# Issuing each 512-column weight product of TensorE as two of 256 columns

### What does this kernel compute?

```python
D_MODEL = 1024; SEQ = 256; D_FF = 2816

def swiglu(x, w_gate, w_up, w_down):
    return (jax.nn.silu(x @ w_gate) * (x @ w_up)) @ w_down

def dsa_mixer(x, ...):
    h = x @ w_in                      # 1024 -> 648
    q = (c_q @ w_uq); q_idx = (c_q @ w_iq)
    ...
    return out @ w_o

def hgrn2_mixer(x, lb, w_in, g_norm, w_o):
    h = x @ w_in                      # 1024 -> 4096
    ...

def second_block(x, ...):
    qkv = (y @ w_qkv[i])              # 1024 -> 3072
    ...
    h = h + conv_ffn(y, w_up[i], conv_w[i], conv_b[i], w_down[i])
```

### What was edited?

In `products`, each of the three matmuls is issued as two neighbouring ones of 256 columns when the product has more than 256 columns. Both have the same stationary rows; the first writes the left half of the bank, the second the right half. The order is low rows (left, right), high rows by low weights (left, right), high rows by high weights (left, right). Only the very first matmul of a group opens the bank (`start`), and both of the last pair carry `stop`. The unit of 136 columns is issued as before.

```diff
--- before.py
+++ after.py
@@ -1540,9 +1540,14 @@
 
                 xh, xl = (xhi if xh is None else xh), (xlo if xl is None else xl)
                 rows = slice(r * P, (r + 1) * P)
-                mm(dst, xl[:, k, rows], whi[:, slot, cols], start=first, stop=False)
-                mm(dst, xh[:, k, rows], wlo[:, slot, cols], start=False, stop=False)
-                return mm(dst, xh[:, k, rows], whi[:, slot, cols], start=False, stop=last_)
+                n_ = cols.stop - cols.start
+                parts = [(dst, cols)] if n_ <= 256 else \
+                    [(dst[:, a:a + 256], slice(cols.start + a, cols.start + a + 256)) for a in (0, 256)]
+                for lhs, rhs, opens, ends_ in ((xl, whi, first, False), (xh, wlo, False, False), (xh, whi, False, last_)):
+                    for j, (d_, c_) in enumerate(parts):
+                        ins = mm(d_, lhs[:, k, rows], rhs[:, slot, c_], start=opens and j == 0, stop=ends_,
+                                 skip_group_check=True)
+                return ins
 
             def turn_and_up(u, bank, name, rows, ready):
```

### Where does the old version spend its time?

The page is one execution under the profiler, slowest core; times in us unless marked ns, Lnnn a source line. Parts: engine busy times, 40 slices in busy tenths (PEclk is TensorE's granted clock), DMA queues, the critical chain, the costliest instruction groups (busy, mean ns, idle before and its releaser), DMA issues.

```text
span 1089.0 us, 12967 instructions
## 1 busy us (share of the span) xinstructions
PE 1005.0 (92%) x4713; PEld 832.9 (76%) x4713; DVE 654.9 (60%) x998; ACT 474.0 (44%) x567; POOL 150.2 (14%) x142
## 2 busy tenths in 40 slices
PE   5879989999998998997899999978989989999995
PEld 3667868888886887887688888867877768888883
DVE  3674566555557765888665555566446467766674
ACT  3453234344443455533334433343455346556552
POOL 2120000000000755623000000001000002112120
PEclk8895589999999999978899999998999999999997
DMA  7681135665555563310665555555650145555630
GB/s 266 119 114 55 62 116 194 193 193 192 192 168 181 171 218 116 116 39 1 194 212 193 179 189 187 178 192 182 211 182 25 53 136 179 192 181 175 194 104 39
DMA packets 103478, 165.64 MB, mean 152 GB/s; under 512 B 3916, under 2 KB 72555, under 8 KB 103441
## 3 DMA queue, kind: packets, MB, share of 16 engines
q1 hardware_dynamic: 99952, 152.61, 43.1%
q0 software_dynamic: 3488, 12.53, 5.3%
HBM read 160.93 MB, written 4.19 MB: 152 GB/s over the span
## 4 chain that ended last, share of the span: by engine, by line
PE 68%; issue 19%; DVE 7%; ACT 4%; DMA 1%; POOL 1%; SPq 0%; POOLq 0%; DVEq 0%; ACTq 0%
PE PG L1543 9%; PE PG L1545 9%; PE PG L1544 9%; PE PA L1543 9%; PE PA L1544 9%; PE PA L1545 9%; PE PA L1824 3%; PE PA L1626 3%; PE TB L1634 2%; PE TB L1524 2%; ACT whi L576 2%; DVE wlo L585 1%; DMA raw<-in_att_w_in 1%; DVE h L1024 1%; PE TB L1700 1%
## 5 line engine op out<-in xcount | busy, mean ns | idle before, releaser
L585 DVE TENSOR_TENSOR wlo<-raw,whi 128x2048 fp32r<-128x2048 f32 x140 | 322.9, 2309 | 229.8 <-ACT whi L576 229.7
L576 ACT ACTIVATE whi<-raw 128x2048 fp32r<-128x2048 f32 x142 | 270.7, 1908 | 222.3 <-PE PA L1545 125.1
L1543 PE MATMUL PG<-whi,xlo 128*128 128x512 f32 x608 | 244.2, 402 | 11.1 <-DVE wlo L585 6.5
L1545 PE MATMUL PG<-whi,xhi 128*128 128x512 f32 x608 | 239.9, 394 | 0.0
L1544 PE MATMUL PG<-wlo,xhi 128*128 128x512 f32 x608 | 239.7, 394 | 0.0
L1543 PEld LDWEIGHTS PG<-whi,xlo 128*128 128x128 f32 x608 | 116.5, 192 | 35.6 <-DVE wlo L585 6.9
L1543 PE MATMUL PA<-whi,xlo 128*128 128x512 f32 (+1 forms) x312 | 126.0, 404 | 10.8 <-DVE xlo L1470 5.0
L1545 PEld LDWEIGHTS PG<-whi,xhi 128*128 128x128 f32 x608 | 116.0, 191 | 24.9
L1544 PEld LDWEIGHTS PG<-wlo,xhi 128*128 128x128 f32 x608 | 116.4, 191 | 23.1
L1544 PE MATMUL PA<-wlo,xhi 128*128 128x512 f32 (+1 forms) x312 | 123.8, 397 | 0.0
L1545 PE MATMUL PA<-whi,xhi 128*128 128x512 f32 (+1 forms) x312 | 123.3, 395 | 0.0
(11 more groups left out here) (244 smaller groups left out, 1101.5 us busy)
## 6 DMA issues: line engine op xcount, KB each, us to landing
raw<-in_ffn_w_gate SPq DMA_DIRECT2D x44, 512.0 KB, 4.0
raw<-in_ffn_w_up SPq DMA_DIRECT2D x44, 512.0 KB, 4.9
raw<-in_ffn_w_down SPq DMA_DIRECT2D x22, 1024.0 KB, 4.8
raw<-in_w_up SPq DMA_DIRECT2D x44, 512.0 KB, 4.6
raw<-in_hgrn_w_in SPq DMA_DIRECT2D x16, 1024.0 KB, 5.3
raw<-in_w_qkv SPq DMA_DIRECT2D x12, 1024.0 KB, 5.2
raw<-in_w_down SPq DMA_DIRECT2D x11, 1024.0 KB, 4.9
raw<-in_att_w_o SPq DMA_DIRECT2D x4, 1024.0 KB, 5.2
```

The source lines that it names most:

```text
L576: nc.scalar.activation(whi[:, s, 0:n_], raw[:, s, 0:n_], ACT.Copy).then_inc(S("w_hi"), 1)
L585: nc.vector.tensor_tensor(wlo[:, s, 0:n_], raw[:, s, 0:n_], whi[:, s, 0:n_].bitcast(F32), ALU.subtract).then_inc(S("w_lo"), 1)
L1543: mm(dst, xl[:, k, rows], whi[:, slot, cols], start=first, stop=False)
L1545: return mm(dst, xh[:, k, rows], whi[:, slot, cols], start=False, stop=last_)
```

### How fast was the old version?

| | before |
|---|---|
| median of 3 runs | 1089.66 us |
| span of the profiled execution | 1089.0 us |
| mean granted TensorE clock | 0.934 |
| PE busy (matmuls) | 1005.0 us, 92%, 4713 instructions |
| PEld busy (weight loads) | 832.9 us, 76%, 4713 instructions |
| DVE busy | 654.9 us, 60% |
| ACT busy | 474.0 us, 44% |
| POOL busy | 150.2 us, 14% |
| DMA, mean over the span | 152 GB/s |
| chain that ended last, TensorE's share | 68%, and 19% in which it waited for nothing that the profile shows |

### What happened to the run time?

Run time went up by 2.7%.

The changed kernel took 1115.88 us, the median of 4 runs (1114.80 to 1130.86), beside 1089.80 us for the kernel before (4 runs, 1088.75 to 1090.41): 1.0272 times as long, 95% interval 1.0207 to 1.0338. The forecast was 1135 us; the sum overshot by 19 us. The profiled execution took 1115.26 us, with a span of 1113.5 us.

A forecast was written before the change was run, and what follows sets the result against it. The prediction took TensorE to bound the kernel where the change acts; 3432 products at 13.3 ns more each add 45.7 us to the 1090 us before, giving 1135 us, range 1089 to 1180 us.

The forecast's parts named there:

- the sum: Whole kernel: 3432 products times 13.3 ns, +45.7 us, giving 1135 us; slower by over 0.2% had chance 0.72.
- The price of a half: 512-column loop products: 13.3 ns paid once per instruction, so a half takes 120 ns, a pair 240 instead of 226.7 ns.
- an extra that grows with the columns: Split products: 13.3 ns as one sixteenth of the stream, a half 113.3 ns, time 1090 us; within 0.2%: 0.23.
- a load and a stream that hinder each other: Split products: weight load and stream, both near 110 ns, get in each other's way; 127 ns a half, +94 us.
- the least time of a short product: Short products on TensorE: each pays for its weight load, about 111 ns, read from 136-column and 64-column products.
- the rest of the kernel was taken to stay as it was: Outside the products: no work removed, DVE and ACT have slack, so a pair's extra cost is added whole.
- the price of the halves: All 3432 products on TensorE's path: 13.3 ns more for each pair, +45.7 us.

### Why was the prediction right in direction and pace, and too high by 19 us?

**The main cause.** The kernel is slower because, at TensorE's full clock, each of its wide weight products costs 240.0 ns as two halves, where it cost 226.7 ns as one matmul. For 3432 products these 13.3 ns are 45.8 us, on the engine that bounds the kernel. With the split made only behind the first attention, and the same clock in that attention as before, the trace lost 42.0 us over 135 units of weights, whose 3240 products at 13.3 ns make 43.2 us.

**The price of a half was right.** The prediction read that a 512-column product takes 13.3 ns more than its 213.3 ns of streaming, took this for a cost of each matmul, and so put a half at 106.7 + 13.3 = 120 ns. The trace after shows twelve pairs in 2.88 us, which is 120.0 ns a half. Its rival, an extra that grows with the columns, would have left a pair at 226.7 ns; another, a load and a stream that hinder each other, would have made a half 127 ns. The price does not depend on the neighbour: with the three matmuls of the left half issued ahead of the three of the right one, the pace was 120.0 ns again. What the prediction did not see is that the price belongs to the full clock. At the half clock (1.2 GHz) a 512-column product and a pair of halves both took 427 ns, with no extra. The Trainium skill, "TensorE: Matmul & The Clock Gate", section "Back-to-back issue gap", gives 2.5 ns over the stream for an isolated matmul at the full clock. In the traces here, with a weight load ahead of each float32r matmul, it is 13.3 ns, and the measurement decides.

**There is a floor, and it is close.** The prediction took some 111 ns as the least time of a short product, from 136-column products that started 111.8 ns apart. It read 110 ns for products of 64 columns from a stretch of 3.68 us for 32, but that is 115 ns with the end of the last one in it; the trace has their starts 111 to 112 ns apart. With each product split into 384 and 128 columns a pair took 286.7 ns, though its columns and its number of matmuls are those of the even split. If the long part takes 173.3 ns, the short one takes 113.3 ns rather than the 66.7 ns that its columns and the fixed part would make. The even halves, at 120 ns, lie only just above that floor. The prediction put the floor down to the weight load; the runs show the floor, not what makes it. The Trainium skill, "TensorE: Matmul & The Clock Gate", section "LDWEIGHTS (loading the stationary operand)", has a load take its columns divided by 1.2 in ns, an estimate of 106.7 ns for 128. The 111.6 and 113.3 ns at the full clock lie within 7 ns of it, but at the half clock the pair of 384 and 128 columns took 532.5 ns, which leaves 212.5 ns for the short part if the long one takes 320 ns.

**What failed: the rest of the kernel was taken to stay as it was.** The forecast added the price of the halves to the time before, 1135 us in all, and the median came at 1115.9. Most of the missing time is not in the products. The start of VectorE's work on a unit of weights is a mark in every trace. At the last mark ahead of the first attention the changed kernel was 0.2 us late, and at the first one behind it 16.0 us early, because TensorE was granted 1.00 of its clock (2.4 GHz) in most of the attention instead of 0.50 (1.2 GHz). An attention head then took 1.94 us instead of 3.58 us. Behind the attention the changed kernel lost 40.6 us, close to the price of the halves.

**The change does not buy that clock.** The unchanged kernel, in 22 executions, took 1076.0 to 1080.4 us eight times, with mean clocks of 0.946 to 0.952, and 1088.2 us or more fourteen times, with 0.931 to 0.937 where these were recorded. The changed one took 1114.8 to 1116.5 us three times (0.953 to 0.959) and 1130.9 us once (0.936). With the halves ahead of the attention only, a profiled execution of 1090.8 us had the clock at 0.50 in the attention, behind the very code that ran ahead of a full-clock attention in the profile after. Compared like with like, the change costs 1130.9 - 1089.9 = 41.0 us at the low clock, with one execution of the changed kernel, and 1115.3 - 1077.7 = 37.6 us at the high one (medians). The prediction started from a kernel of the low kind, and beside the changed one of that kind its 1135 us were 4 us too high. The measured 26 us set changed executions that mostly had the high clock beside four of the old kernel that by their times all had the low one.

What decides between the two in one execution is open, and whether the change shifts the odds is not shown. Between 45 and 80 us TensorE had waited several times in both profiles, the longest for 2.9 us, and the last two waits ahead of the fall of the clock were alike: 0.88 and 0.57 us before, 0.78 and 0.67 us after, where the clock did not fall. In the kernel before, the clock stayed at 0.50 from 78 to 132 us, although the profile shows TensorE busy without a gap from 80 to 120 us; the rows don't show why it wasn't raised sooner. The Trainium skill's page "TensorE: Matmul & The Clock Gate", section "What's actually happening", says that the number of matmuls that run at the low clock as a kernel starts varies between its runs. The two kinds of execution here also differ from run to run, but they arise in the middle of the kernel and last through a whole attention.

**The small remainder.** 45.8 us of price stand beside 41.0 us between executions at the low clock. The products at the half clock, some 80 of the 3432, paid nothing, which is 1.1 us. Ahead of the attention TensorE waits for other engines anyway: 96 products at 13.3 ns are 1.3 us, and the kernel with halves everywhere was only 0.2 us late at 50 us (some of these 96 are among the 80). The rest was not measured apart.

### What carries over to other kernels?

On a TensorE that is kept full, count matmuls as well as columns: here each float32r matmul with its own weight load cost, at the full clock, its columns at 2.4 GHz plus 13.3 ns, and not less than about 111 ns, so use the widest form that a bank takes. At the half clock the split cost nothing, so look at the granted clock before counting such a price. Read the pace from starts in a stretch without waits, and check it with a form of another width in the same trace, as the 136-column products did here. Before a difference of one or two per cent is put down to a change, compare the granted clock of the stages that it does not touch, and compare only executions that agree there.

### What did the runs show of the hardware?

- One program on one core can have two levels of time. The first attention ran at 0.50 or at 1.00 of the clock with the same code, a head in 3.58 or 1.94 us. Two traces with the same code from the attention on, one with each clock there, were 16.8 us apart just behind it and 18.2 us at the last mark. The kernel before took about 1090 or about 1077 us; no profile of it at the faster level was taken, only mean clocks.
- At the full clock the 13.3 ns are the same for 512 and for 256 columns, and whether the same or other stationary rows stand next. At the half clock they are absent: 427 ns for 512 columns, one matmul or two. Where in the engine the 13.3 ns arise, no run here shows.
- Short products have a floor that goes with the clock. At the full clock 136 columns took 111.6 ns, and a 128-column part behind a 384-column one took 113.3 ns if the long part took 173.3 ns. At the half clock the same short part took 212.5 ns if the long one took 320 ns.
